# Two scatters in place of three after the last expert block, with the low parts added on VectorE

## The edit

In the last block alone, ScalarE evicts the main rows first, then the 32 low rows into y_low (a part of a weight buffer that is no longer in use), then the 32 high rows. VectorE adds the two into y_ext. GpSimd starts the main scatter as soon as the main rows are there, waits for the sums, and starts the extra scatter; the third scatter and its wait are gone.

```diff
+        y_low = raw[0].rearrange("p k n -> p (k n)")[0:EXT, 0:D]
...
                     until(y_ok, 2 * b + 2)
                     scatter(y_main, P, idx_cur[:, 0:1])
+                    if last:
+                        until(sum_ok, GU * b + SUM_AHEAD + GU + 2)
                     scatter(y_ext, EXT, idx_cur[0:EXT, 1:2])
                     if last:
                         until(y_out, OUT_AHEAD + 48 * b + 48)
-                        scatter_low()
-                        until(y_out, OUT_AHEAD + 48 * b + 64)
...
+                def y_take_last(b, n):
+                    act.wait_ge(mm_done, TILES * b + MM_AHEAD + MC * (GU + 2 + n) + MC)
+                    if n == 0:
+                        act.wait_ge(y_free, b + 1)
+                        act.wait_ge(cur_ok, b + 1)
+                    cols = slice(n * HALF, (n + 1) * HALF)
+                    nc.scalar.activation(y_main[:, cols], dn[n][:], ACT.Copy, scale=gate_cur[:, 0:1]).then_inc(y_ok, 1)
+                    nc.scalar.activation(y_low[:, cols], mm[EXT:2 * EXT, MC + n, :], ACT.Copy, scale=gate_cur[EXT:2 * EXT, 1:2])
+                    nc.scalar.activation(y_ext[0:EXT, cols], mm[0:EXT, MC + n, :], ACT.Copy,
+                                         scale=gate_cur[0:EXT, 1:2]).then_inc(ext_read, 1)
...
+                        take = y_take_last if last else y_take
                         if c_ == CHUNKS - 1:
-                            y_take(b, 0)
+                            take(b, 0)
                         if c_ == CHUNKS:
-                            y_take(b, 1)
+                            take(b, 1)
...
                 body(final, True)
+                for n in range(2):
+                    cols = slice(n * HALF, (n + 1) * HALF)
+                    dve.wait_ge(ext_read, 2 * final + EXT_AHEAD + n + 1)
+                    nc.vector.tensor_tensor(y_ext[0:EXT, cols], y_low[:, cols], y_ext[0:EXT, cols], ALU.add).then_inc(sum_ok, 1)
```

## What the kernel has to compute

```python
def expert_block(args):
    xb, e = args
    gu = xb @ w_gate_up[e] + b_gate_up[e]
    gate = jnp.minimum(gu[:, :D_EXPERT], SWIGLU_LIMIT)
    up = jnp.clip(gu[:, D_EXPERT:], -SWIGLU_LIMIT, SWIGLU_LIMIT)
    act = gate * jax.nn.sigmoid(SWIGLU_ALPHA * gate) * (up + 1.0)
    return act @ w_down[e] + b_down[e]

y = lax.map(expert_block, (x_disp, block_expert)).reshape(n_pad, D)
out = jax.ops.segment_sum(y * row_gate[:, None], row_token, num_segments=T)
...
return rms_norm(x, g_final)
```

## Where the time went without the edit

| What | us |
|---|---|
| Median of the runs (2220.0 to 2222.61) | 2220.28 |
| The profiled execution's own time | 2214.89 |
| Its span | 2213.2 |
| Last evictions begin on ScalarE | 2169.26 |
| Third scatter begins on GpSimd | 2178.78 |
| combine() begins to read acc_rows | 2187.08 |

### Profiler output for the unedited kernel

One profiled execution on the slowest core, in us unless ns is written; L12 is line 12 of the kernel. 1 busy time (PEld: TensorE's weight loads), 2 busy tenths in 40 slices (PEclk: granted clock), 3 DMA queues, 4 the chain that ended last, 5 costly groups with the idle time before them and its releaser, 6 DMA issues. The chain is left out here.

```text
span 2213.2 us, 41404 instructions
## 1 busy us (share of the span) xinstructions
PE 2075.9 (94%) x13739; PEld 1839.0 (83%) x13740; DVE 1735.2 (78%) x2259; ACT 1448.5 (65%) x2215; POOL 742.6 (34%) x672
## 2 busy tenths in 40 slices
PE   7989999789599999999999999999999999999992
PEld 5767777578489999899999998899998999999991
DVE  5247778657687899798987798999898998787982
ACT  5135555423276877677876776888776887767862
POOL 0022222100133445333443354344453343333530
PEclk9999998699699999999999999999999999999996
DMA  5110000342588999898998898999898998888955
GB/s 166 39 38 10 20 20 20 102 149 92 172 291 256 292 320 321 277 291 280 318 285 266 265 313 275 292 318 320 279 314 275 292 320 282 268 267 266 309 172 179
DMA packets 377317, 499.62 MB, mean 226 GB/s; under 512 B 13936, under 2 KB 289392, under 8 KB 377232
## 3 DMA queue, kind: packets, MB, share of 16 engines
q1 hardware_dynamic: 362080, 447.41, 61.5%
q0 software_dynamic: 15184, 51.52, 9.9%
HBM read 453.01 MB, written 45.88 MB: 225 GB/s over the span
## 5 line engine op out<-in xcount | busy, mean ns | idle before, releaser
L1622 PE MATMUL mm<-x_s,w_hi 128*128 128x320 f32 (+1 forms) x4096 | 1021.6, 342 | 16.2 <-DVE pieces L1515 10.0
L1624 PE MATMUL mm<-x_s,w_lo 128*128 128x160 f32 (+1 forms) x4096 | 940.7, 230 | 0.0
L1622 PEld LDWEIGHTS mm<-x_s,w_hi 128*128 128x128 f32 x4096 | 771.9, 188 | 25.4 <-DVE pieces L1515 12.9
L1624 PEld LDWEIGHTS mm<-x_s,w_lo 128*128 128x128 f32 x4096 | 784.7, 192 | 1.2
L1470 DVE TENSOR_TENSOR w_lo<-raw,w_hi 128x2048 fp32r<-128x2048 f32 x192 | 439.4, 2288 | 95.0 <-ACT w_hi L1383 93.2
L1470 DVE TENSOR_TENSOR w_lo<-x,w_hi 128x2048 fp32r<-128x2048 f32 x192 | 438.2, 2290 | 72.4 <-ACT w_hi L1383 72.4
L1383 ACT ACTIVATE w_hi<-x 128x2048 fp32r<-128x2048 f32 x192 | 365.1, 1912 | 86.3 <-PE mm L1648 86.3
L1383 ACT ACTIVATE w_hi<-raw 128x2048 fp32r<-128x2048 f32 x192 | 367.6, 1915 | 0.3
L1304 POOL DMA_INDIRECT acc_rows<-x,idx_cur x64 | 122.9, 1920 | 604.6 <-ACT x L1415 594.9
L1341 POOL TENSOR_TENSOR pieces<-pieces 128x320 f32<-128x320 f32 x128 | 254.6, 1989 | 134.0 <-ACT pieces L1438 134.0
L1404 ACT ACTIVATE bias_dn<-mm,b_gu 128x160 f32<-128x160 f32 x512 | 186.2, 387 | 125.5 <-PE mm L1624 125.5
(11 more groups left out here) (269 smaller groups left out, 3279.6 us busy)
## 6 DMA issues: line engine op xcount, KB each, us to landing
raw<-in_w_gate_up SPq DMA_DIRECT2D x160, 1024.0 KB, 6.8
x<-in_w_gate_up SPq DMA_DIRECT2D x96, 1024.0 KB, 8.2
x<-in_w_down SPq DMA_DIRECT2D x96, 1024.0 KB, 5.6
raw<-in_w_down SPq DMA_DIRECT2D x32, 1024.0 KB, 5.0
h_rows<-H SPq DMA_DIRECT2D x9, 512.0 KB, 2.7
X<-in_x SPq DMA_DIRECT2D x8, 512.0 KB, 6.8
w_qk<-in_w_in SPq DMA_DIRECT2D x8, 512.0 KB, 4.0
w_qk<-in_w_out SPq DMA_DIRECT2D x8, 512.0 KB, 3.3
```

What stands on the lines that cost most here:

```text
L1622: nc.tensor.matmul(dst[:, :, 0:width], hi_[:, ko, m * P:(m + 1) * P], x_s[:, ko, :, 0:width], start=ko == 0, stop=False)
L1624: ins = nc.tensor.matmul(dst[:, 0, 0:width], lo_[:, ko, m * P:(m + 1) * P], x_s[:, ko, 0, 0:width], start=False, stop=ko == KO - 1)
```

## Expected

The prediction took a serial chain after the last matmul (evictions, scatter descriptors, data, block's end, acc_rows reads) as the bound; 5.4 + 0.6 = 6.0 us less gave 2214.3 us, 8 times in 10 between 2211.5 and 2218.0.

## Timing with the edit

Run time stayed within half a per cent, down by 0.36%.

The changed kernel took 2212.19 us (median of 8 runs, 2206.57 to 2215.61) against 2220.53 us for the kernel before (8 runs, 2218.54 to 2222.61). The ratio is 0.9964, with a 95% interval of 0.9954 to 0.9974, so 8.0 us less, and between 5.8 and 10.2. It is faster by over 0.2%, as forecast; the forecast gain was 6.0 us.

A forecast was written before the change was run, and what follows sets the result against it.

The forecast's parts named there:

- serial chain: Experts' tail after the last matmul: ScalarE evictions, GpSimd's scatter descriptors, data, block's end and acc_rows reads set the end.
- the head start: Last block's tail: main rows evicted first start the main scatter 0.59 us earlier; second scatter also 0.6 us earlier, add hidden.
- The size of the removed scatter: Tail: without the third scatter and its wait, the last data ends some 5.4 us sooner (2177.3 against 2182.7).
- the sum: Tail: 5.4 us from the removed scatter plus 0.6 us from the earlier second scatter gives 6.0 us.
- combine(): Stage behind the tail: a relative copy, its loads, row scaling and stores all shifting together.
- The feared costs: Longer programs slowing loop fetch, 10 us; weaker, a late add holding the second scatter 1 or 2 us, gain near 4.
- The way to a slower kernel: Loop: longer ScalarE and VectorE programs shift fetching, some 0.3 us per block, 10 us, about 2224 us; slower: chance 0.04.

## Looking back

### Why the prediction was right, and which step was off

The time fell because the third scatter and its wait are gone. With that scatter alone put back into the changed kernel (into spare rows, same size, same wait) the time was 2219.99 us against 2220.05 for the kernel before, a ratio of 0.9999 (0.9989 to 1.0008), and in the trace the first read of acc_rows (the rows in DRAM into which the scatters add) came 5.73 us later after the last matmul.

What bounds the kernel there: the prediction said a serial chain of evictions, descriptors, scatter data and the end of the programs. The runs agree in both directions. Taking the third scatter out shortens it by what that scatter took; evicting the main rows last in the changed kernel, which starts the main scatter 1.26 us later, makes the first read 1.39 us later. One link of the chain has slack, the second scatter's start: see the head start below. The reason why a merge pays is that the low parts go to the rows that the high parts had just been added to, so their scatter could only be issued once the earlier one had landed; added in SBUF, they need neither. The Trainium skill, page "DMA: Bandwidth & Descriptors", section "Rules for kernel authors", says the same of any accumulating DMA beside another access of the same bytes: wait for the earlier one's semaphore. No run here leaves that wait out; its price is in the traces, 4.22 us of GpSimd's idle time ahead of the third scatter.

The size of the removed scatter: predicted 5.4 us from the ends of the data in the kernel before (2177.3 to 2182.7). That stretch is 1.45 us from the end of the first data to GpSimd's next step (2177.33 to 2178.78), 1.40 us of descriptors, and 2.5 us until the last data is through. The runs put the scatter on either side of it. Put back into the changed kernel it cost 5.73 us of the tail; taken out of a kernel that has the new order but all three scatters it was worth 5.28 us (17.54 against 12.26). From the end of the last data to the first read it is 4.4 us before (2182.7 to 2187.08) and 4.4 us after (2175.08 to 2179.45), so this part only moved, as the sum took it to. The Trainium skill, page "DMA: Bandwidth & Descriptors", section "Anatomy of one DMA - SWDGE (gpsimd) path", puts a fixed 2.0 us to a transfer issued by GpSimd, most of it the confirmation that the last byte has landed; the 1.45 us here would fit as that larger part. Its formula of 2.0 us and the bytes by 436 GB/s would give an estimate of 2.6 us for 64 rows of 4 KB; in the trace the third scatter's descriptors and data alone took 3.9 us, and the trace decides.

The head start of the new order: here one step failed. The prediction had the main scatter and the second one both 0.6 us earlier, with the low parts' eviction and the add hidden behind the main scatter's descriptors. The main scatter did start 0.56 us earlier (1.90 us after the last matmul's start against 2.46), but the second only 0.34 us (4.02 against 4.36). With the order changed alone, without low parts and add, the second was 0.56 us earlier too. The three evictions follow each other by 0.70 us, not by 0.59, and the add takes 0.68 us and ends at 2170.41 in the changed kernel's trace, before the main scatter's descriptors do at 2170.70; yet GpSimd goes on only 0.51 us after these, where it was 0.30 us before, and 0.30 us in a kernel that evicts the extra rows first, where the sums were there before the main scatter began. So the second scatter lost some 0.2 us; why a wait that is met during the descriptors costs this was not tested.

The tail did not lose this 0.2 us. The data of the two scatters ended 8.49 us after the last matmul's start before, and 7.89 us in the changed kernel: 0.60 us sooner, the whole forecast head start. With the order alone it ended after 7.88 us, although the second scatter started 0.22 us sooner there than in the changed kernel. The DMA engines were nearly fully busy from the main scatter's first data on (DMA shares of 0.91 to 1.09 from 2171 to 2175 us in the changed kernel's trace), so the end was set by when that data began and how much there was in all. That the second scatter's descriptors were ready before the main data was through is inferred from this.

The sum: counted by the ends of the data, as the prediction did, the first pair of traces gives 5.4 + 0.6 = 6.0 us, and the tail was 5.98 us shorter. Counted by runs it is 5.73 + 0.25 or 5.28 + 0.70, from one trace of each kernel, so the split is known to about 0.3 us only. The main scatter's start, the data and the end of the programs behaved as the sum needed. The second scatter's start, from which the sum took its 0.6 us, did not; that this start had slack was not in the prediction, and there it had luck.

The medians gave 8.3 us in the first comparison and, by the ratio, 6.0 us (3.3 to 8.4) when both programs were run again. The stages ahead of the tail end up to 7.8 us apart in two traces of one program, so the 2 us above the tail's gain are not shown to belong to the change. In the first pair of traces 0.67 us came from combine(), where the prediction expected an unchanged copy: that stage took 26.12 us in the first trace of the kernel before and 24.9 to 25.5 us in all the other traces, the second of the kernel before among them.

The feared costs did not come. The way to a slower kernel was that longer programs on ScalarE and VectorE would be fetched otherwise in the loop, at 0.3 us in each block or 10 us in all; no row or run shows such a 0.3 us. The changed kernel with its third scatter put back keeps these programs and is level with the kernel before, so they cost nothing that its interval of 2 us would show.

### What to carry to other kernels

After the last matmul of this kernel no other engine's work covers a transfer, so a small DMA costs its whole round trip: 64 rows of 4 KB cost 5.3 to 5.7 us here. The 32 like it in the loop run while TensorE is at work; what they cost was not measured. Where two accumulating transfers go to the same rows, add their sources on an idle engine first, even at the price of an eviction and an add more (the add was 0.68 us; it started the second scatter some 0.2 us later, and the data ended no later). Put the extra eviction behind that of the main rows: with it ahead of them the main scatter started 0.70 us later than in the kernel before. And when a change acts in one stage, read that stage from a mark inside it, here from the last matmul: the tail then repeats within 0.04 us from trace to trace, where whole executions of one program differ by up to 11.6 us (2213.03 to 2224.60 for the kernel before).

### What was not expected of the hardware

The stages ahead vary more between executions than the change is worth: 2205.96 to 2217.24 us for the changed program within one comparison. In the traces most of it arises up to the main scatter of the first block. The windows up to that scatter, and from there to the last matmul, in the two traces of the changed kernel (mean granted clock of TensorE, DMA share and GB/s are the last three figures):

```profile
0.00:657.00 657.00, 574.91 (x2926) 459.50 (x2928) 424.05 (x761) 306.64 (x683) 103.69 (x209) 0.92 0.29 94
657.00:2167.00 1510.00, 1495.24 (x10815) 1373.81 (x10814) 1304.65 (x1476) 1129.11 (x1507) 636.37 (x460) 1.00 0.90 283
```
```profile
0.00:666.00 666.00, 585.66 (x2929) 469.19 (x2931) 425.31 (x761) 306.83 (x683) 101.62 (x209) 0.91 0.29 93
666.00:2175.00 1509.00, 1494.85 (x10811) 1373.75 (x10810) 1304.81 (x1476) 1129.05 (x1506) 636.48 (x460) 1.00 0.91 283
```

In the seven traces that scatter starts at 657.68 to 659.57 us where the mean clock up to it was 0.92, and at 662.55 to 666.10 us where it was 0.90 or 0.91; each of the two programs has a trace of either kind. From there to the last matmul the clock was 1.00, that is 2.4 GHz, in all seven, and the stretch took 1508.9 to 1511.3 us in six of them; only in the first trace of the kernel before was it 1503.6 us. So a lead won early mostly stays. Whole executions go the same way: of 61 of the kernel before, those with a mean clock of 0.967 have a median of 2215.6 us (8 executions), those with 0.962 one of 2222.1 us (7). What makes the clock differ, and whether it is the only cause, was not tested.

ScalarE's evictions of 512 columns out of PSUM follow each other by 0.59 us where 64 and 128 partitions alternate, and by 0.70 us from a main eviction to one of 32 partitions and from one of those to the next. From one of 32 partitions back to a main one it is 0.58 or 0.59 us; the smaller tile is not cheaper. The duration shown for each is 0.66 to 0.69 us in all of these cases.
